# Moving steps in the order of work of a fused attention and mixture-of-experts layer

**Profiler page.** The page is one execution under the profiler, slowest core; times in us unless marked ns, Lnnn a source line. Parts: engine busy times, 40 slices in busy tenths (PEclk is TensorE's granted clock), DMA queues, the critical chain, the costliest instruction groups (busy, mean ns, idle before and its releaser), DMA issues.

```text
span 1515.7 us, 18818 instructions
## 1 busy us (share of the span) xinstructions
PE 1455.6 (96%) x7145; PEld 1197.8 (79%) x7148; DVE 1313.3 (87%) x1320; ACT 1106.0 (73%) x1197; POOL 235.3 (16%) x120
## 2 busy tenths in 40 slices
PE   6999888989999999999999999999999999999996
PEld 5887767776788888888888888888888888888885
DVE  5799776548799999999999999999999999999995
ACT  6666554445777787788877787888778778887773
POOL 1222000011111111211111112111111221111101
PEclk9999979999999999999999999999999999999998
DMA  5422111168999999999999999999999999999991
GB/s 159 139 70 56 42 43 42 45 245 314 334 366 359 373 370 369 363 378 364 369 367 376 367 372 368 375 371 364 356 369 374 361 371 368 368 367 363 382 362 34
DMA packets 102308, 448.53 MB, mean 296 GB/s; under 512 B 18497, under 2 KB 23617, under 8 KB 69377
## 3 DMA queue, kind: packets, MB, share of 16 engines
q1 hardware_dynamic: 89808, 428.32, 73.1%
q0 software_dynamic: 9792, 18.90, 5.1%
q10 hardware_dynamic: 2608, 0.01, 0.1%
HBM read 440.89 MB, written 23.07 MB: 306 GB/s over the span
## 4 chain that ended last, share of the span: by engine, by line
PE 84%; DVE 10%; ACT 2%; issue 2%; DMA 1%; POOL 1%; ACTq 0%; POOLq 0%; DVEq 0%
PE ps L1950 68%; PE ps L1712 2%; PE ps L1714 2%; PE ps L1713 2%; PE ps L1960 2%; PE ps L1919 2%; PE ps L1724 2%; PE ps L1911 2%; DVE work L1390 1%; DVE top L1389 1%; DVE nmax L1401 1%; PE ps L1815 1%; DVE W L570 1%; DMA out_dram<-ysb 1%; PE ps L1786 0%
## 5 line engine op out<-in xcount | busy, mean ns | idle before, releaser
L775 DVE TENSOR_TENSOR whl<-wraw,whl 128x2048 fp32r<-128x2048 f32 x384 | 865.8, 2288 | 84.5 <-ACT whl L770 77.7
L770 ACT ACTIVATE whl<-wraw 128x2048 fp32r<-128x2048 f32 x384 | 732.7, 1918 | 208.2 <-PE ps L1950 208.2
L1950 PE MATMUL ps<-whl,xT 128*128 128x512 f32 x3120 | 732.1, 392 | 1.6 <-issue 1.3
L1950 PEld LDWEIGHTS ps<-whl,xT 128*128 128x128 f32 x3120 | 581.7, 188 | 123.5 <-issue 2.0
L1950 PE MATMUL ps<-whl,aT 128*128 128x512 f32 x1488 | 346.1, 391 | 0.4 <-DVE whl L775 0.4
L1950 PEld LDWEIGHTS ps<-whl,aT 128*128 128x128 f32 x1488 | 276.9, 188 | 56.8 <-DVE whl L775 0.8
L939 POOL DMA_INDIRECT out_dram<-ysb,idx x32 | 100.3, 3135 | 453.6 <-ACT ysb L1224 440.2
L930 POOL DMA_INDIRECT xg<-h_rows,idx x32 | 88.4, 2762 | 471.2 <-DVE idx L1608 463.5
L1712 PE MATMUL ps<-W,HT 128*128 128x512 f32 (+1 forms) x184 | 71.9, 391 | 5.4 <-DVE W L570 4.4
L1714 PE MATMUL ps<-W,HT 128*128 128x512 f32 (+1 forms) x184 | 68.9, 374 | 0.0
L1713 PE MATMUL ps<-W,HT 128*128 128x512 f32 (+1 forms) x184 | 68.6, 373 | 0.0
(11 more groups left out here) (248 smaller groups left out, 1363.0 us busy)
## 6 DMA issues: line engine op xcount, KB each, us to landing
wraw<-in_w_gu_dram SPq DMA_DIRECT2D x256, 1024.0 KB, 8.0
wraw<-in_w_down_dram SPq DMA_DIRECT2D x128, 1024.0 KB, 7.2
WR<-in_w_in_dram SPq DMA_DIRECT2D x20, 512.0 KB, 3.7
WR<-in_w_o_dram SPq DMA_DIRECT2D x8, 512.0 KB, 3.7
xs<-in_x_dram SPq DMA_DIRECT2D x4, 512.0 KB, 7.8
WR<-in_x_dram SPq DMA_DIRECT2D x4, 512.0 KB, 3.6
out_dram<-WR SPq DMA_DIRECT2D x4, 512.0 KB, 2.6
h_rows<-WR SPq DMA_DIRECT2D x4, 512.0 KB, 2.6
```

The costliest lines, as they stand in the source:

```text
L770: act.activation(whl[:, n % HL, 0, :], wraw[n % RAW], ACT.Copy).then_inc(chunk_hi, 1)
L775: eng.tensor_tensor(whl[:, n % HL, 1, :], wraw[n % RAW], whl[:, n % HL, 0, :].bitcast(F32), ALU.subtract).then_inc(chunk_lo, 1)
L1950: ins = pe.matmul(bank, a[x_][j], w[:, b, j, 512 * q:512 * q + 512], start=c == NG and j == 0 and n == 0, stop=last and j == nj - 1 and n ...
```

**Timings so far.**

- time, median of 3: 1518.77 us (1517.85 to 1522.21)
- profiled execution, own time: 1517.85 us
- its span: 1515.7 us
- PE busy: 1455.6 us, 96%
- DVE busy: 1313.3 us, 87%
- ACT busy: 1106.0 us, 73%
- POOL busy: 235.3 us, 16%
- mean granted TensorE clock: 0.985 of full speed
- DMA: 448.53 MB, mean 296 GB/s
- chain that ended last: PE 84%, DVE 10%, ACT 2%, issue 2%, DMA 1%, POOL 1%

**Reference program.**

```python
h = rms_norm(x, g_attn)
proj = h @ w_in                       # queries, keys, values, indexer parts
# group A: an indexer picks the top 128 keys of each row (k_sel = 512 // 4),
#          8 heads of width 64 attend to those keys; one shared key and value head
# group B: 4 heads, each softmax(q1 k1) - lam * softmax(q2 k2), then @ v, RMSNorm per head
# queries and keys: RMSNorm per head, rotary embedding by `positions`; masks causal by chunks of 64
x = x + concat(y_a, y_b) @ w_o
h = rms_norm(x, g_ffn)
top_vals, top_idx = top_k(h @ w_router + b_router, 4)     # 4 of 32 experts
gates = softmax(top_vals)
for each expert e, for its rows:
    gu = h @ w_gu[e] + b_gu[e]        # 1024 -> 2048
    act = clamped_swiglu(gu)
    y = (act @ w_down[e] + b_down[e]) * gate
out = x + sum of y over the experts of a row
```

**Change tried.** It only moves steps; no operation is added or left out.

- The sine and cosine arguments (`angles`) are worked out first of all in the plan, ahead of the first transposes of the input, and not behind the first two projections.
- In each attention unit ACT does its exponential in the step `score`, ahead of the copy of the probabilities transposed two units earlier (`turn_p`); it stood behind that copy. `turn_p` itself now stands behind the steps on the weights of the output projection and behind the search.
- The mixing, `turn_y` and output projection of tiles 0, 1 and 2 move to later units; the eight pieces start at units 34, 44 and 54 (31, 41 and 51 before), and the steps up to the routing of those tiles move with them. Tile 3 stays.
- Dense product 1 moves on PE from behind expert 0's gate and up chunks to behind its chunk 5, dense product 3 from behind expert 1's chunk 5 to behind its chunk 3. ACT's copy of dense product 3 moves from behind its split of the second down chunk of expert 0 to behind its split of expert 1's chunk 7.

```diff
--- before.py
+++ after.py
@@ -103,11 +103,11 @@
 
 
 LATE = {13: [("mix_a", 0)], 21: [("mix_a", 1)],
-        27: [("mix_b", 0)], 29: [("mix_scale", 0)], 30: [("turn_y", 0, 0), ("turn_y", 0, 1)],
-        35: [("mix_b", 1)], 37: [("mix_scale", 1)], 40: [("turn_y", 1, 0), ("turn_y", 1, 1)],
-        44: [("mix_b", 2)], 46: [("mix_scale", 2)], 50: [("turn_y", 2, 1), ("mix_a", 2)], 53: [("turn_y", 2, 0)],
+        30: [("mix_b", 0)], 32: [("mix_scale", 0), ("turn_y", 0, 0)], 33: [("turn_y", 0, 1)],
+        36: [("mix_b", 1)], 38: [("mix_scale", 1)], 43: [("turn_y", 1, 0), ("turn_y", 1, 1)],
+        44: [("mix_b", 2)], 46: [("mix_scale", 2)], 51: [("mix_a", 2)], 53: [("turn_y", 2, 1), ("turn_y", 2, 0)],
         59: [("mix_b", 3)], 61: [("mix_scale", 3)], 63: [("turn_y", 3, 1)], 66: [("mix_a", 3)], 67: [("turn_y", 3, 0)]}
-for _t, _n in enumerate((31, 41, 51, 64)):
+for _t, _n in enumerate((34, 44, 54, 64)):
     for _k in range(KD):
         LATE.setdefault(_n + _k, []).append(("out_proj", _t, _k))
     for _d, _kind in ((8, "post"), (9, "turn_x1"), (9, "post_mean"), (10, "post_norm"), (11, "route")):
@@ -122,7 +122,7 @@
     for m in range(4):
         pieces.remove(m)
         if m == 0:
-            plan += [("turn_h", 0, FIRST), ("turn_h", 1, FIRST)]
+            plan += [("angles",), ("turn_h", 0, FIRST), ("turn_h", 1, FIRST)]
         plan += [("w_hi", m), ("w_lo", m)]
         if m == 0:
             plan += [("turn_h", 2, FIRST), ("turn_h", 3, FIRST)]
@@ -132,7 +132,7 @@
         if m == 3:
             plan += [("turn_h", 2, REST), ("turn_h", 3, REST)]
         plan += [("proj", 1, m)]
-    plan += [("angles",), ("setup",)]
+    plan += [("setup",)]
     scores = [("iscore", t, h) for t in range(1, T) for h in range(HI)]
     search = [("topk", t, r) for t in range(1, T) for r in range(ROUNDS_TOPK)]
 
@@ -161,16 +161,14 @@
             plan.append(("score", n))
         if product_of(n - 1) and product_of(n - 1)[0] == "B":
             plan.append(("combine", product_of(n - 1)))
-        if product_of(n - 2):
-            plan.append(("turn_p", product_of(n - 2)))
-        if n < UNITS:
-            plan.append(("exp", n))
         if n >= 24:
             if pieces:
                 plan.append(("w_hi", pieces.pop(0)))
             lower()
         if n >= 32:
             next_search(1)
+        if product_of(n - 2):
+            plan.append(("turn_p", product_of(n - 2)))
         if product_of(n - 3):
             plan.append(("values", product_of(n - 3)))
         for st in LATE.get(n, []):
@@ -275,7 +273,7 @@
 RAW, HL = 8, 4
 LEAD = 2
 SIG_TOP = 1.0 / (1.0 + math.exp(-ALPHA * LIMIT))
-DENSE_AT = [(0, 3), (0, NG), (1, 1), (1, 5)]
+DENSE_AT = [(0, 3), (0, 5), (1, 1), (1, 3)]
 ROUNDS = SEQ // P
 
 
@@ -1065,8 +1063,8 @@
                         act.wait_ge(rel_used, v - 1)
                     act.activation(rel[:, v % 2, 0:w], ps[:, S_BANK + v % 2, 0:w], ACT.Relu) \
                        .then_inc(score_read, 1)
-                elif kind == "exp":
-                    n, v = st[1], SCORE[("score", st[1])]
+                elif kind == "score":
+                    n, v = st[1], SCORE[st]
                     t, j = unit(n)
                     w = keys_of(t)
                     act.wait_ge(max_ok, n + 1)
@@ -1256,12 +1254,10 @@
                         if c == 6:
                             if i + 1 < E:
                                 pick_gu(r, i + 1)
-                        if is0(r) and i == 1 and c in (2, 5):
-                            dense_rows((2, 5).index(c) + 1)
+                        if is0(r) and i == 1 and c in (2, 5, 7):
+                            dense_rows((2, 5, 7).index(c) + 1)
                     for c in range(NG, NCH - 1):
                         split_hi(act, r, i - 1, c)
-                        if is0(r) and i == 1 and c == NG + 1:
-                            dense_rows(3)
                     sigmoid(r, i)
                     if i + 1 < E:
                         turn_x_hi(r, i + 1)
@@ -2013,8 +2009,6 @@
                 gate_up_bias(r, 0)
                 gate_up(r, 0)
                 turn_x(r, 1)
-                if is0(r):
-                    dense_bias(DENSE_AT.index((0, NG)))
                 for i in range(1, E):
                     gate_up(r, i)
                     if i + 1 < E:
```

**Outcome.** Change in run time: +0.9%.

The changed kernel takes 1531.78 us (median of 5 executions, 1530.14 to 1537.57), the kernel before beside it 1519.72 us. The ratio over all executions is 1.009 with a 95% interval of 1.007 to 1.011: slower by 12.1 us by these medians and by 13.7 us by the ratio, where 5 us faster was forecast.

What follows compares the result with a forecast made beforehand. PE was taken to bound the kernel, 96% busy. From 1518.8 us, 8 us off in attention, 1 us off at the start and 5 us added in the experts gave about 1514 us, range 1507 to 1521.

Steps and rivals of the forecast that it cites:

- an exponential that no longer queues behind a copy: Attention: with tile 2's later routing, takes away perhaps half of two PE waits, 3 us of 6.24.
- The wait of 3.56 us ahead of the last output projection: Attention: PE idle behind a late exponential and its copy; one of two waits expected to lose about half.
- The later output projections: Attention: three units more between mixing and transposes; with the exponential and later routing, about 8 us off.
- the wait of 4.78 us: Attention: PE idle for the transposes of tile 1's mixed rows; three units more should remove it whole.
- The other two waits of the forecast: Attention: PE's 2.68 us for a combination on DVE and 3.56 us before the last output projection; half to go.
- The rotary arguments first: Start: DVE's angle chain leaves the weight splits' way, ACT's sine work precedes the first copies; 1 us off.
- the whole 4.4 us that PE waits for the first weight splits: Start: PE's wait for weight splits behind DVE's angle chain, which would no longer stand before them.
- The dense products: 5 us of loss forecast: Experts: PE's fourth down chunk about 4 us later, and about 1 us for the moved dense product.
- let ACT stand 7.5 us: Experts: ACT's third dense copy waits some 7.5 us for a DMA, with two down splits behind it.
- the product that leaves PE's idle gap: Experts: the dense product that filled an idle gap of PE now costs about another 1 us.
- The rule that a microsecond of PE's idle time in the first 420 us is one at the end: Whole kernel: PE idle removed before 420 us comes off the end, and idle put in is added.
- The strongest way to a slower time that the forecast named: ACT's full 7.5 us stall, plus attention's PE-bound part 4 us longer with only 4.78 us saved: 1525 us.

Runs made afterwards that it cites:

- the table alone: The kernel before with only the table of late steps changed (output projections of tiles 0 to 2 at units 34, 44, 54): 1520.28 us against 1519.37 us, ratio 1.0006.

**Why the prediction was wrong.**

The kernel became slower by 0.9% (1.007 to 1.011), and the main cause is one swap in ACT's queue. ACT does the exponential of an attention unit now ahead of the copy of probabilities that were transposed two units earlier. With this swap alone made in the old kernel the time rose by 0.43% (0.27 to 0.58), and with ACT's old order put back in the changed kernel (the swap, and the copy's place behind the weight and search steps) the ratio fell from 1.009 to 1.0049. Nearly half of the loss is this. The dense products of experts 0 and 1 come next and may be as large by the times (0.36%); the traces put them at some 2 to 3 us.

**The exponential ahead of the copy: the sign was wrong.** The forecast counted "an exponential that no longer queues behind a copy", together with the later routing of tile 2, as 3 us of gain. It asked which of the two was freed and not what each waits for. The copy needs only PE's transposes, which were done; the exponential needs DVE's row maximum, and DVE has rounds of the search and weight splits in front of that. Put first, it holds the ready copy back. ACT's idle time ahead of the maximum rose from 35.9 to 80.3 us, and PE's waits for the copy from 7.8 to 19.2 us (to 19.5 us with the swap alone). With the swap alone PE's idle time from the first attention unit to the ranking of the rows behind the routing rose by 3.6 us only, and its busy time by 7.4 us for the same products, at a mean granted clock of 0.92 and not 0.94; that the waits brought the lower clock is likely and wasn't tried by itself. The wait of 3.56 us ahead of the last output projection, which the forecast leaned on, showed the price already. In the old kernel PE had done the transposes by 313.2 us, and ACT copied them only behind the exponential of the last unit, which waited for its maximum:

```profile
315.34 0.69 ACT L1091 ACTIVATE raw<-ps,nmax 128x512 f32<-128x512 f32 x1 [3.25 <-DVE nmax L1401]
...
316.59 0.60 ACT L1101 ACTIVATE sq<-ps 128x512 f32<-128x512 f32 x1
```

This copy stands behind that exponential in either order, so the swap couldn't free it; it made the same thing happen in other units. The Trainium skill says the same of these queues in "PSUM — Partial Sum Buffer", section "Engine vs sequencer instructions": "ScalarE/VectorE/GpSimdE queues are strict FIFO." The traces agree: in the changed kernel ACT stood idle until 165.83 us, for 4.61 us, and for the last 1.1 us of them the copy behind the waiting exponential was ready.

**The later output projections: about 8 us forecast with the swap, none measured.** The forecast was that three units more between mixing and transposes take away the wait of 4.78 us whole. For this tile (tile 1) they are two units more, and the wait wasn't for the mixing. PE, at the transposes of tile 0's projected rows, waited until DVE had taken tile 1's first turned rows out of the buffer, and in the old kernel that stood, on ACT and DVE, behind the sum that follows tile 0's output projection:

```profile
233.30 1.23 DVE L1511 TENSOR_TENSOR WR<-ps,WR 128x1024 f32<-128x1024 f32 x1
...
237.46 0.69 DVE L1449 TENSOR_TENSOR stk<-ps,stk 128x512 fp32r<-128x512 f32 x1
```

The table moves both by three units, so they meet again: with the table alone changed PE waited 2.47 and 1.22 us there, and 3.16 us in the same way at the transposes of tile 0's mixed rows, where it had not waited before. The other two waits of the forecast fell with the table alone by more than the half assumed (2.68 us to 0.68 us, and the 3.56 us wait is gone, as tile 2's routing no longer stands ahead of the last maximum). In all the table brought the ranking 1.5 us forward, and 0.4 us of that stood at the first unit already.

One thing was left out. SP, the engine that issues the loads, asks for the first 6 MB of expert weights behind tile 2's routing, which moved with the table. In the changed kernel it does so 15.9 us ahead of the last write of the normed rows, in the old one 25.4 us. The write then took 7.60 us to land, the gather of the first expert's rows behind it started late, and PE waited 4.3 us for it in place of 1.4 us and did its next work at a lower clock (a mean granted clock of 0.58 between 360 and 365 us). With the table alone the wait was 4.2 us and the ratio 1.0006 (0.9995 to 1.0017). That the late landing of the write comes from the weights asked for shortly before, and delays the gather, is read from the traces (from the ranking to the first expert product the three kernels with the old table took 12.3 us, and the five with the new one 16.1 to 17.1 us); it wasn't tried with the loads alone moved.

**The rotary arguments first: 1 us of gain forecast, a loss instead.** The forecast counted the whole 4.4 us that PE waits for the first weight splits as behind the angles; 2.9 us of them were, and these did go. It priced ACT's sine work and its table load, and not the input. The positions were there at 9.40 us, so ACT's copies of the transposed input, which could run from 8.30 us, stood until 13.44 us, and PE's first projection started 5.0 us late. Attention's first unit was 3.2 us late. With the old place put back the span was 2.5 us shorter; the timed ratio, 1.0085 (1.0057 to 1.0113), doesn't resolve it. A 2 KB load that lands as late as this is listed among the DMA issues of the changed kernel (engine, operation, count, size, median us to landing):

```profile
posi<-in_positions_dram ACTq DMA_DIRECT2D x1, 2.0 KB, 8.1
```

The Trainium skill, in "DMA: Bandwidth & Descriptors", section "Rules for kernel authors", says that an access whose last dimension is strided becomes one descriptor for each element. The trace agrees in its count: the queue of this load and of two like it moved 0.01 MB in 2608 packets, and the three loads hold 2560 elements of four bytes. That the count of packets is what makes the load late isn't shown.

**The dense products: 5 us of loss forecast, and 2 to 5.5 us found.** The direction was right, the parts weren't. The forecast let ACT stand 7.5 us, which makes PE 4 us late, and added 1 us for the product that leaves PE's idle gap. ACT stood 4.07 us, as the DMA that it waits for took 7.8 us from its issue to ACT's copy and not 11.4 us, and PE waited only 1.2 us behind it; the product cost 1.1 us, as forecast. From the first product of expert 0 to the bias product of expert 2 the changed kernel took 2.1 us longer than the old one. Over all the traces the four kernels with the old places took 66.6 to 68.9 us there, three with the new places 71.0 to 71.5 us, and the fourth, in which ACT did stand 6.5 us, 75.6 us. The timed difference, 1.009 against 1.0054 with the old places put back, is larger; in the profiled execution of that kernel PE also kept its full clock, as in no other, where the changed one fell to the lower level for 12 products (3.02 against 4.58 us).

**The rule that a microsecond of PE's idle time in the first 420 us is one at the end held, but idle time wasn't all.** From the bias product of expert 2 on, the two traces differ by a constant 12.8 us. But the forecast counted idle time alone, and products at the lower clock cost as well, as the 7.4 us above show in part. The strongest way to a slower time that the forecast named, 1525 us, was short of the measured 1531.78 us, since it held neither the swap nor the gather to be a loss; its first part, ACT's stall at its full 7.5 us, didn't come. The forecast's own sum gives 1514.8 us.

What stays open: how the losses share out when they meet. The parts put back one at a time account for about 0.41% (the order), 0.36% (the dense products), 0.06% (the table) and 0.05% (the arguments, 2.5 us or 0.16% by the trace), and each of these is known to some 0.3% only. With ACT's order the swap and the later place of the copy were put back together; the swap alone, 0.43%, leaves nothing for the rest that these intervals could show.

**What to carry to other kernels.**

Before two steps of one in-order queue are swapped, look at what each waits for at that place: the step whose inputs are ready goes first, and one that waits for an engine with other work queued shouldn't stand ahead of it, whatever the queue's share of busy time. When a block of work is moved, list who else keys on its end; here the DMA queue took its cue from a routing step, and the little that was gained in attention was given back at the gather. When two kernels are compared at a point in the middle, count first what each has done by then: a lead can be work put off. A step put first in the program runs no earlier than its slowest load, and what stands behind it waits as well.

**What the runs showed of the hardware.**

- A 512 KB write of the normed rows, issued 15.9 us behind the first of six 1 MB loads on the same queue, took 7.60 us to land (7.3 to 7.9 us in the five kernels with the late table); the median write of that kind takes 2.6 us in the kernel before.
- A 2 KB load of positions took 8.1 us at the start (6.8 to 8.3 us over the eight kernels), about as long as a 1 MB load of weights (8.0 us) in the steady stretch.
- Two executions with the same idle gap of PE (2.01 and 2.00 us) in front of the same 12 products ran them in 4.61 and 3.02 us: whether the clock fell to the lower level wasn't fixed by the gap alone. Of four kernels with a gap of 2.0 us there, three had a mean granted clock of 0.72 in the 6 us behind it, and one of 1.00.
- A write of one dense product (512 KB) that ACT had to wait for took 11.4 us from its issue to ACT's next copy in the kernel before, 7.8 us in the changed one, and 10.3 us in the changed one with the old table.
